# Summing the late modulation products by VectorE instead of TensorE in a streaming encoder layer

**Trace summary.** How to read it: one execution, slowest core, us unless ns; L and a number is a source line. 1 busy time by engine, 2 the same in 40 slices (tenths; PEclk the granted TensorE clock), 3 DMA queues, 4 the chain that set the end, 5 groups by cost and what they waited for, 6 DMA issues and landing times.

```text
span 1034.1 us, 26814 instructions
## 1 busy us (share of the span) xinstructions
PE 995.1 (96%) x10988; PEld 914.6 (88%) x10988; DVE 521.6 (50%) x1200; ACT 447.0 (43%) x991; POOL 359.7 (35%) x318
## 2 busy tenths in 40 slices
PE   6999999999999989998899999999999999999996
PEld 4899999899998666776788999999999999999996
DVE  4500000078006666666547756888888887800003
ACT  4433323354345444554432355555555556711113
POOL 1164344342332433600252354333233342133330
PEclk9999999999999999999999999999999999999998
DMA  9986756334412000002332632232423323232212
GB/s 356 395 299 228 247 189 212 107 126 148 137 45 60 13 14 13 14 24 76 126 98 85 204 122 82 74 90 82 121 81 95 108 81 97 60 110 85 84 57 87
DMA packets 118182, 122.33 MB, mean 118 GB/s; under 512 B 5396, under 2 KB 102848, under 8 KB 115656
## 3 DMA queue, kind: packets, MB, share of 16 engines
q1 hardware_dynamic: 112864, 111.86, 33.2%
q10 hardware_dynamic: 5224, 9.10, 2.7%
HBM read 108.33 MB, written 15.23 MB: 119 GB/s over the span
## 4 chain that ended last, share of the span: by engine, by line
PE 85%; DVE 7%; ACT 4%; issue 2%; POOL 1%; ACTq 1%; DVEq 0%; POOLq 0%
PE ps L1964 60%; PE ps L2586 21%; PE ps L2328 1%; DVE s_sb L1542 1%; PE ps L2228 1%; DVE hl L1356 1%; DVE Pb L1513 1%; ACT x_sq L871 0%; POOL w_lo L685 0%; DVE XX L1523 0%; PE ps L2619 0%; POOL w_lo L839 0%; ACTq L857 0%; DVE rbx L1369 0%; PE ps L2115 0%
## 5 line engine op out<-in xcount | busy, mean ns | idle before, releaser
L1964 PE MATMUL ps<-hh,w_hi 128*128 128x274 f32 x832 | 176.1, 294 | 1.5 <-DVE hl L1356 0.7
L685 POOL TENSOR_TENSOR w_lo<-w_raw,w_hi 128x2048 fp32r<-128x2048 f32 x22 | 101.4, 4607 | 213.9 <-ACT w_hi L881 197.2
L1964 PE MATMUL ps<-hl,w_hi 128*128 128x274 f32 x832 | 172.9, 290 | 1.0 <-DVE al L1878 1.0
L1964 PE MATMUL ps<-hh,w_lo 128*128 128x274 f32 x832 | 173.2, 290 | 0.0
L1964 PEld LDWEIGHTS ps<-hh,w_hi 128*128 128x128 f32 x832 | 131.5, 189 | 11.7 <-issue 9.9
L1964 PEld LDWEIGHTS ps<-hl,w_hi 128*128 128x128 f32 x832 | 131.5, 189 | 1.2 <-DVE al L1878 1.2
L1964 PEld LDWEIGHTS ps<-hh,w_lo 128*128 128x128 f32 x832 | 131.6, 190 | 0.8 <-issue 0.8
L833 POOL TENSOR_TENSOR ws_lo<-w_raw,ws_hi 128x512 fp32r<-128x512 f32 x63 | 80.6, 1294 | 144.8 <-DVE ps L1796 130.3
L2586 PE MATMUL ps<-th,ws_hi 128*128 128x274 f32 x336 | 97.5, 290 | 0.0
L2586 PE MATMUL ps<-tl,ws_hi 128*128 128x274 f32 x336 | 97.4, 290 | 0.0
L2586 PE MATMUL ps<-th,ws_lo 128*128 128x274 f32 x336 | 97.1, 289 | 0.0
(11 more groups left out here) (438 smaller groups left out, 2288.0 us busy)
## 6 DMA issues: line engine op xcount, KB each, us to landing
w_raw<-in_w_ffn_in SPq DMA_DIRECT2D x44, 512.0 KB, 4.5
w_raw<-in_w_in SPq DMA_DIRECT2D x42, 512.0 KB, 5.0
ada_l<-in_w_ada SPq DMA_DIRECT2D x16, 1024.0 KB, 6.6
ada_w<-in_w_ada SPq DMA_DIRECT2D x8, 1024.0 KB, 13.4
w_raw<-in_w_ffn_out SPq DMA_DIRECT2D x16, 384.0 KB, 3.9
w_raw<-in_w_ffn_out SPq DMA_DIRECT2D x16, 320.0 KB, 3.2
g_d<-gst SPq DMA_DIRECT2D x16, 274.0 KB, 2.2
gring<-g_d SPq DMA_DIRECT2D x16, 274.0 KB, 3.2
```

Of the source, the lines that this page charges most:

```text
L685: pool.tensor_tensor(w_lo[:, s, 0:cols], w_raw[:, s, 0:cols], w_hi[:, s, 0:cols].bitcast(F32), ALU.subtract).then_inc(lo_done, 1)
L1964: return pe.matmul(out, lhsT, rhs, start=start, stop=stop)
```

**Old kernel.**

| what | value |
|---|---|
| median of three runs | 1036.46 us |
| span of the profiled execution | 1034.1 us |
| TensorE busy over the span | 995.1 us, 96% |
| VectorE, ScalarE, GpSimd busy | 521.6, 447.0, 359.7 us |
| TensorE on the chain that ended last | 85% of the span |
| VectorE busy from 68.5 to 138.5 us, and from 138.5 to 213.4 us | 0.69 and 4.82 us |
| GpSimd busy in the same two stretches | 32.02 and 25.56 us |

**Reference program.**

```
mod = silu(c) @ w_ada + b_ada                      # (2, 1024) @ (1024, 6144)
sh1, sc1, gt1, sh2, sc2, gt2 = split(mod, 6)       # 1024 columns each
h = rmsnorm(x, g0) * (1 + sc1) + sh1               # early: before the projection
z = h @ w_in                                       # 1024 x 5376
...                                                # band attention, RWKV-7, merge
x = x + gt1 * (merged @ w_out)                     # late: gt1, sh2, sc2, gt2
h2 = rmsnorm(x, g1) * (1 + sc2) + sh2
x = x + gt2 * ((silu(gg) * u) @ w_ffn_out)         # u, gg from h2 @ w_ffn_in
```

**Modification.** The sixteen late row blocks become blocks of 256 rows and 1024 columns, four to each of four half sections (gt1, sh2, sc2, gt2). VectorE multiplies each row of a block by its element of `silu(c)`, for the prompt and the sample apart, and adds it into two accumulators of 128 x 1024 (`ada_acc`); the tile of ones then lets TensorE sum each accumulator over its 128 partitions, after units 3, 6, 9 and 11. Four sections are copied out and turned instead of two, after units 4, 7, 10 and 12. The late loads are asked for between the unit loads by another rule. The accumulators lie where the attention bias is loaded, so that load, and the masking of it by VectorE, come later.

```diff
-    ACC, TRB = (7, 7, 6), (None, 7, 6)
+    ACC, TRB = 7, 6
...
+        ada_acc = [at(f"ada_acc{s}", [P, D], E + 45056 + 4 * D * s) for s in range(2)]
...
-        NLATE = (NSEC - 1) * KD
-        NFLIP = NSEC + 1
-
-        def late_upto(u):
-
-            return max(0, min(NLATE, -(-NLATE * (u - 1) // 10)))
+        NHALF = 2 * (NSEC - 1)
+        NLATE = 4 * NHALF
+        NFLIP = 2 + NHALF
+
+        SUM_AT, FLIP_AT = (3, 6, 9, 11), (4, 7, 10, 12)
+
+        def late_asked(u):
+
+            return min(NLATE, 2 - (-NLATE * (u - 2) // 10))
...
             def late(n):
                 if n >= 3:
                     sp.wait_ge(late_used, n - 2)
-                sp.dma_start(ada_l[n % 3][:, :], ada_rows(1 + n // KD, n % KD)).then_inc(late_in[n % 3], 16)
+                a, c0 = n % 4, UC + n // 4 * D
+                sp.dma_start(ada_l[n % 3][:, :].rearrange("p (a c) -> p a c", a=2),
+                             w_ada[0][2 * a * P:2 * (a + 1) * P, c0:c0 + D].rearrange("(a p) c -> p a c", p=P))\
+                    .then_inc(late_in[n % 3], 16)
...
             for i in range(3, U_MG):
                 sp.wait_ge(lo_done, i - 1)
                 columns(w_in, i * UW, i % 2)
-                while asked < min(NLATE, late_upto(i - 3) + 3):
+                while asked < late_asked(i):
                     late(asked)
                     asked += 1
-            while asked < NLATE:
-                late(asked)
-                asked += 1
+            assert asked == NLATE
...
-                if i == 4:
-                    act.wait_ge(skew_out, 16)
-                    act.dma_start(bias[:, :, :], bass.AP(tensor=skew_d.tensor, offset=P - 1,
-                                                         ap=[[NH * EXT - 1, P], [EXT, NH], [1, T]])).then_inc(bias_in, 16)
...
+            act.wait_ge(skew_out, 16)
+            act.dma_start(bias[:, :, :], bass.AP(tensor=skew_d.tensor, offset=P - 1,
+                                                 ap=[[NH * EXT - 1, P], [EXT, NH], [1, T]])).then_inc(bias_in, 16)
...
-            def mod_section(sec):
-
-                dve.wait_ge(late_used, sec * KD)
-                dve.tensor_copy(ada_sb[:, :], ps[:, ACC[sec], :]).then_inc(ada_copied, 1)
-                dve.wait_ge(ada_tr, sec + 2)
-                m = mod[:, sec * 2 * KD:(sec + 1) * 2 * KD, :].rearrange("p (j b) s -> p j b s", b=4)
-                got = ps[:, TRB[sec], :].rearrange("p (b j r) -> p j b r", b=4, j=4)[:, :, :, 0:2]
-                ba = par[:, BADA + sec * 2 * KD:BADA + (sec + 1) * 2 * KD].rearrange("p (j b) -> p j b", b=4)
-                tt(m, got, ba.unsqueeze(3).to_broadcast([P, 4, 4, 2]), ALU.add).then_inc(mod_set, 1)
-            norm0()
-            mod_section(1)
-
-
-            for t, (_, rows_) in enumerate(TILES):
+            def ada_rows(n):
+
+                hs, a = divmod(n, 4)
+                dve.wait_ge(late_in[n % 3], (n // 3 + 2) * 16)
+                if hs and a == 0:
+                    dve.wait_ge(ada_sum, ADA_SUM + hs)
+                for i in range(2):
+                    rows_ = ada_l[n % 3][:, i * D:(i + 1) * D]
+                    for s in range(2):
+                        c = sc2[:, 2 * a + i, s:s + 1]
+                        if a == 0 and i == 0:
+                            ins = sts(ada_acc[s][:, :], rows_, c, None, ALU.mult)
+                        else:
+                            ins = stt(ada_acc[s][:, :], rows_, c, ada_acc[s][:, :], ALU.mult, ALU.add)
+                    if i == 0:
+                        link(ins)
+                ins.then_inc(late_used, 1)
+                dve.wait_ge(late_used, n + 1)
+
+            def ada_out(hs):
+
+                dve.wait_ge(ada_sum, ADA_SUM + hs + 1)
+                dve.tensor_copy(ada_sb[:, :], ps[:, ACC, :]).then_inc(ada_copied, 1)
+
+            def mod_half(hs):
+
+                base = GT1 + hs * KD
+                dve.wait_ge(ada_tr, hs + 3)
+                m = mod[:, base:base + KD, :].rearrange("p (j b) s -> p j b s", b=4)
+                got = ps[:, TRB, :].rearrange("p (b s j r) -> p j b s r", b=4, s=2, j=2)[:, :, :, :, 0]
+                ba = par[:, BADA + base:BADA + base + KD].rearrange("p (j b) -> p j b", b=4)
+                tt(m, got, ba.unsqueeze(3).to_broadcast([P, 2, 4, 2]), ALU.add).then_inc(mod_set, 1)
+
+            def v_tokens(t):
+                rows_ = TILES[t][1]
                 dve.wait_ge(vtok_mm, t + 1)
                 dve.tensor_copy(vtok[0:rows_, t, :], ps[0:rows_, 5, :]).then_inc(vtok_ev, 1)
-            dve.wait_ge(bias_in, 16)
-            link(dve.memset(bias[0:L, :, T - L:T], NEG))
-            mod_section(2)
+            norm0()
+            dve.wait_ge(sc2_ready, 1)
+            for n in range(4):
+                ada_rows(n)
+            ada_out(0)
+            ada_rows(4)
+            mod_half(0)
+            for n in range(5, 8):
+                ada_rows(n)
+            ada_out(1)
+            ada_rows(8)
+            mod_half(1)
+            v_tokens(0)
+            ada_rows(9)
+            v_tokens(1)
+            ada_rows(10)
+            ada_rows(11)
+            ada_out(2)
+            v_tokens(2)
+            ada_rows(12)
+            ada_rows(13)
+            mod_half(2)
+            v_tokens(3)
+            ada_rows(14)
+            ada_rows(15)
+            ada_out(3)
+            v_tokens(4)
+            mod_half(3)
...
+            dve.wait_ge(bias_in, 16)
+            link(dve.memset(bias[0:L, :, T - L:T], NEG))
...
-            def ada(rows_, sec, k):
-
-                for j in range(4):
-                    ins = mm(ps[32 * j:32 * j + 32, ACC[sec], :], sc2[:, k, :], rows_[:, j * 512:(j + 1) * 512],
-                             k == 0, k == KD - 1)
-                return ins
-
-            def ada_flip(sec):
-
-                pe.wait_ge(ada_copied, sec + 2)
+            def ada_total(hs):
+
+                pe.wait_ge(late_used, 4 * hs + 4)
+                pe.wait_ge(ada_copied, hs + 2)
+                for s in range(2):
+                    for j in range(2):
+                        g = 64 * s + 32 * j
+                        ins = mm(ps[g:g + 32, ACC, :], ones[:, 0:32], ada_acc[s][:, j * 512:(j + 1) * 512])
+                ins.then_inc(ada_sum, 1)
+
+            def ada_flip(hs):
+
+                pe.wait_ge(ada_copied, hs + 3)
+                pe.wait_ge(mod_set, hs + 2)
                 for b in range(4):
-                    ins = pe.transpose(ps[:, TRB[sec], b * P:(b + 1) * P], ada_sb[:, b * P:(b + 1) * P], ident[:, :])
+                    ins = pe.transpose(ps[:, TRB, b * P:(b + 1) * P], ada_sb[:, b * P:(b + 1) * P], ident[:, :])
                 ins.then_inc(ada_tr, 1)
...
-            done, flipped = 0, 1
             first_units()
             for i in range(U_MG):
                 if i >= 2:
                     unit(i, i % 2, i * 2 + T_QKV, [terms(hh, hl, m) for m in range(2)])
-                if flipped < NSEC and done >= flipped * KD:
-                    ada_flip(flipped)
-                    flipped += 1
-                while done < late_upto(i):
-                    if done == KD:
-                        pe.wait_ge(ada_copied, 3)
-                    pe.wait_ge(late_in[done % 3], (done // 3 + 2) * 16)
-                    ada(ada_l[done % 3], 1 + done // KD, done % KD).then_inc(late_used, 1)
-                    done += 1
+                if i in FLIP_AT:
+                    ada_flip(FLIP_AT.index(i))
+                if i in SUM_AT:
+                    ada_total(SUM_AT.index(i))
                 if 7 <= i < 7 + KS:
                     kv_turn(i - 7)
-            assert flipped == NSEC and done == NLATE
```

More of the change, by code:

```diff
@@ L308, in build @@
         prod_mm, rest_ev, quad_ev, dlo_done, ffa_f32 = xd_free, ktok_ev, vtok_ev, mod0_ready, ada_copied
-        TQ, TH, TL, WSUM, WSHI, WSLO, PROD, REST, QUAD, DLO, FFA = 5, 1, 5, 5, 5, 5, 4, 5, 5, 1, 4
+        TQ, TH, TL, WSUM, WSHI, WSLO, PROD, REST, QUAD, DLO, FFA = 5, 1, 5, 5, 5, 5, 4, 5, 5, 1, 6
         gf_in, yt_mm, ysq_done, yv, yr, yt_done = [sem(n) for n in (
@@ L317, in build @@
         ct_done, CT = sc2_ready, 1
+        ada_sum, ADA_SUM = c_in, 32
         oal_done, OAL = sig_c, 1
@@ L501, in _ @@
             sp.dma_start(xtok_s[:, :], x_sample[0]).then_inc(x_in, 16)
-            def ada_rows(sec, k):
-                return w_ada[0][k * P:(k + 1) * P, sec * UC:(sec + 1) * UC]
             def early(n):
@@ L1387, in half_section @@
                 dve.wait_ge(ada_used, 4 * (i + 1))
-                dve.tensor_copy(ada_sb[:, :], ps[:, ACC[0], :]).then_inc(ada_copied, 1)
+                dve.tensor_copy(ada_sb[:, :], ps[:, ACC, :]).then_inc(ada_copied, 1)
                 dve.wait_ge(ada_tr, i + 1)
@@ L2026, in early @@
                     c = (j // 2) * D + (j % 2) * 512
-                    ins = mm(ps[32 * j:32 * j + 32, ACC[0], :], sc2[:, 2 * a + j // 2, :], ada_w[n][:, c:c + 512],
```

(3 more changed lines are left out.)

**Forecast.** The prediction took TensorE to bound projection units 2 to 12, with delays behind VectorE reaching it: 1036.5 - 9.3 spared + 13 of waits = 1040 us, said as 1039 us since part may overlap, range 1031 to 1045.

**After the run.** New time over old: 1.0035, so close to no change.

The changed kernel takes 1040.47 us (median of 17 runs, 1038.32 to 1044.65) against 1036.72 us for the kernel before (17 runs, 1035.94 to 1039.93): a ratio of 1.0035, 95% interval [1.0025, 1.0045], so it is slower by about 3.6 us (2.6 to 4.7). The forecast was 1039 us with a range of 1031 to 1045.

What follows compares the result with a forecast made beforehand.

Steps and rivals of the forecast that it cites:

- the weights of unit 10: Unit 10: weights queued behind row block 10 are ready 20 us into unit 9, not 14; costs about 6 us.
- VectorE stopped by `w_lo`: Projection units: VectorE stands still while GpSimd makes w_lo; two operations took 5.78 us, not 1.49, beside a 4.59 us w_lo.
- 0.85 us of TensorE: Units 2 to 12: each w_ada row block costs TensorE 0.85 us, the sixteen 13.6 us.
- the spared time: Units 2 to 12: 9.3 us leave TensorE's path, after four new sums (3.4 us) and two more turnings of 0.44 us.
- The waits of the sums: Sums wait for their last row block: about 1 us at the first, about 6 us at the last, behind row block 15.
- 13 us forecast: Delays reaching TensorE in the projection units, from unit 10's late weights and the waiting sums: 13 us added.
- the forecast's sum: Whole kernel: 1036.5 - 9.3 + 13 = 1040 us, said as 1039 us since part may overlap.
- The rival, 1033 us: Row blocks nearer 4 us keep ahead of the last sum; only unit 10's weights cost: about 1033 us; chance faster 0.30.

**Why the prediction was right.**

The kernel became slower, by about 3.6 us, because what TensorE was spared came back as waits behind VectorE. Moving the late products spared TensorE 11.24 us between the start of unit 2 and the start of the gate units (145.94 us instead of 157.18 us, measured with the weights of units 10 and 11 asked first and half of VectorE's work left out, where nothing waits), but the same stretch lost 13.2 us in the changed kernel. The account closes on its trace:

| what | us |
|---|---|
| TensorE spared | -11.24 |
| unit 2 starts later (57.34 instead of 56.19 us) | +1.15 |
| unit 10 waits for its weights | +6.5 |
| unit 10 runs at the lower clock (15.13 instead of 12.26 us) | +2.87 |
| the last sum waits for row block 15 | +2.7 |
| sum; measured at the start of the gate units: 215.35 - 213.37 | +1.98 |

**The main cause: the weights of unit 10.** The prediction said they would be issued about 6 us into unit 9, behind the work of VectorE on row block 10, which stands behind VectorE's copy of V after unit 8; that they would land some 7 us later; and that this would cost about 6 us. The trace shows row block 10 ending at 154.18 us, 5.7 us into unit 9, the weights on their way for 7.11 us, and a wait of 6.5 us. With the slow unit behind it this is 9.4 of the 13.2 us lost. With two late blocks asked behind the weights of units 10 and 11 instead, and nothing else changed, the wait was gone and the kernel took 1035.09 us, 5.4 us less; the rest came back as waits at two sums.

**VectorE stopped by `w_lo`,** the low part of a unit's weights. The prediction took from the trace before that VectorE stands still while GpSimd makes `w_lo`, and that a row block takes about 5 us when it is not stopped. A `scalar_tensor_tensor` took 1.284 us in the median (the forecast said 1.24 us) and up to 5.7 us beside a `w_lo`. When the `w_lo` of units 3 to 13 were cut to 128 of 2048 columns and the weights asked first, no sum waited and the kernel took 1027.06 us; with the full `w_lo` and the weights first, the sums waited 5.6 us and it took 1035.09 us. So with the weights in time it is this stop that makes the sums late: half of VectorE's work with the weights first gave the same 145.94 us as all of its work with the short `w_lo`.

**Terms that were mis-sized.** A row block was priced at 0.85 us of TensorE, from the difference of two chain pieces, and the spared time at 9.3 us; it was 11.24 us, mainly since a row block costs nearer 1 us (13.26 - 12.28 = 0.98 us for one; the 0.85 us is what the second of a pair adds). The sixteen kept TensorE busy for 15.8 us, not 13.6 us. The waits of the sums were put at 1 us and 6 us and were 0 and 2.7 us: VectorE had row block 3 done at 75.25 us, 6.8 us before the first sum; and it was idle for 4.1 us at the end of unit 10, so it began the last two row blocks level with unit 11 and needed 14.9 us for them and a copy of V, against some 12.3 us of the unit. Two terms were not priced at all: the lower clock after the wait, 2.87 us, and the 1.15 us by which unit 2 starts later. The losses came to 13.2 us against 13 us forecast because these errors cancelled, which is luck. With the larger saving the stretch itself lost 2.0 us, not the 3.7 us of the forecast's sum. The whole kernel lost 3.6 us, near that sum, only because another 1.6 us went behind the stretch, for which the forecast had no term.

**The rival, 1033 us,** needed row blocks of about 4 us that keep ahead of the last sum, so that only unit 10 waits. A full one takes four operations of 1.284 us, 5.1 us, when nothing stops it. With half of VectorE's work left out no sum waited, unit 10 still waited 4.6 us, and the kernel took 1033.90 us, as the rival has it.

**What stays open.** By the start of the gate units 2.0 us are lost; the measured loss is about 3.6 us (2.6 to 4.7 by the interval). In the profiled execution another 1.9 us go where the second branch's state ends: from 511.33 to 530.06 us the granted clock was 0.91, where the same work took 16.79 us at 1.00 in the profile before (508.75 to 525.54 us). The run with the weights first had 0.89 there too (500 to 545 us), the run with the weights first and half of VectorE's work 1.00 (420 to 545 us). The mean granted clock of a whole execution was 0.997 or 0.998 in 16 of 20 runs of the kernel before and 0.986 to 0.994 in all 17 of the changed kernel. The wait and the slow work at unit 10 lower that mean by about 0.005 (an estimate from 0.67 over 6.5 us and 0.81 over 15.15 us), which would leave some 0.993; 14 of the 17 runs have 0.992 or less. So in most of them the lower clock may strike elsewhere too, or last longer at unit 10; which of the two, and why the change would bring it, was not shown.

Nor was VectorE's own order tested. VectorE stood idle for 7.61 us in front of the copy of V after unit 8, with row block 10 in its buffer; a `w_lo` ran for some 4.5 us of them (140.73 to 145.43 us). Whether row block 10 ahead of that copy would have freed the queue in time, without another order of the loads, is open.

**What to carry to other kernels.**

An idle engine is only as free as what it shares: before moving work to VectorE beside a GpSimd stage, take from the trace what a VectorE operation costs while GpSimd runs, and subtract the GpSimd time from the idle time. Then follow what waits for the moved work through every queue in which it stands, the engine's own program too: here one 1 MB load held back by a buffer stood ahead of the next weights, and put VectorE, which had nothing to do with those weights, onto the path. Order queues by when their data is needed, and price a wait of TensorE with the slow clock behind it.

**What the runs showed of the hardware beyond what was expected.**

The stop works both ways. The `w_lo` of unit 2, issued while a `scalar_tensor_tensor` of row block 1 was running, took 5.47 us in the changed kernel, not the 4.58 us of the kernel before, and it stands on the path. In the run with the weights first and half of VectorE's work, VectorE had paused for 0.22 us, waiting for its next late block, so that one of its operations ended just as `w_lo` was issued (51.54 us); `w_lo` took 4.60 us and unit 2 began at 56.19 us, as before.

After a wait of 6.5 us unit 10 took 15.13 us (granted clock 0.81), after one of 4.6 us 14.73 us (0.83, with half of VectorE's work left out), after one of 2.9 us at the sum ahead of it 13.23 us (0.92, with the weights first), and without a wait 12.26 us (1.00). A wait of 2.7 us at the last sum of the changed kernel was followed by a sum of 1.07 us and a unit of 12.27 us at 1.00. The same wait with the weights first was followed by a sum of 1.94 us and slower turnings (0.54 from 195.5 to 199.1 us), and only then by a unit of 12.26 us at 1.00. So a short wait may cost clock or not. The Trainium skill describes this gate in "TensorE: Matmul & The Clock Gate", section "What's actually happening": low activity takes the array's clock to 1.2 GHz, and sustained activity brings back 2.4 GHz. The granted clocks here agree with it: 0.67 while TensorE stood for the 6.5 us, 0.81 in the unit behind, and 1.00 in the stretch after that.

A `tensor_scalar` from SBUF to SBUF on 128 x 1024 took 0.748 us in the changed kernel, where a `scalar_tensor_tensor` of that size took 1.284 us; so the row blocks that begin a sum are about 1.1 us shorter.
